# Building the level masks one step ahead instead of two in the chunk-inverse loop of a hybrid decoder layer

## The chip, the cores and the metric

The kernel runs on one core of a Trainium2 chip. The metric is the device time of one execution in microseconds (us), lower is better. TensorE is called PE in the profile, VectorE is DVE, ScalarE is ACT, GpSimd is POOL, and SyncE, which here only issues DMAs, is SP.

## What is computed

One layer of a decoder with three parallel mixers (a short gated convolution, native sparse attention, gated DeltaNet) and a gated ConvFFN, in float32, for 512 prompt tokens and 8 x 4 sample tokens. The change lies in the DeltaNet mixer. Its reference solves, for each chunk and each of 4 heads, a unit lower triangular system:

```python
low = jnp.where(tri_strict, jnp.einsum('nbhid,nbhjd->nbhij', kb, k) * decay, 0.0)
a_mat = low + jnp.eye(C)
u = triangular_solve(a_mat, v * beta[..., None], lower=True, unit_diagonal=True)
w = triangular_solve(a_mat, kb * jnp.exp(gc)[..., None], lower=True, unit_diagonal=True)
```

and then runs the state through the chunks one after the other:

```python
v_new = u_c - w_c @ S
o = (q_c * exp(g_c)) @ S + qk_c @ v_new
S = S * exp(g_last) + (k_c * exp(g_last - g_c)).T @ v_new
```

## The kernel before

Every engine runs its own straight list of instructions and meets the others only through semaphores: an instruction adds to one when it is done, and `wait_ge(sem, n)` holds the engine until the count is there. Each engine takes its list in order.

The layer is worked off in stages: the input projections, the DeltaNet mixer for the prompt and then for the samples, compression of the keys, attention, the output projection, and the ConvFFN, which is about half of the time. The DeltaNet stage of the prompt uses 4 chunks of 128 tokens. It first makes, for each chunk, the negated decayed Gram matrix of the 4 heads side by side ("nl", a 128x512 tile), and sets X and its transpose XT to the identity.

Then comes the loop of the change. It makes the inverse of each chunk's matrix by 7 levels of block doubling. `LEVELS` is the list of its 28 steps, level by level, and the 4 chunks within a level (line 375), so step m is level m // 4 of chunk m % 4. One step is a chain over three engines:

1. DVE, `masked(m)` (lines 1574 to 1578): CT = nl times the mask of the level, a 128x512 product in SBUF. It adds 1 to `l_ct`. There are two CT buffers, and from m = 2 on it waits until the first product of step m - 2 has read the old one.
2. PE, `first_product(m)` (lines 657 to 668): for each head, CT' X, 4 matmuls of 128x128 in float32. It waits for `l_ct` to reach m + 1.
3. ACT, line 1150: T1 = the product, copied from PSUM. Two buffers.
4. PE, `second_product(m)` (lines 670 to 682): for each head X' T1 and T1' X; 8 matmuls, and 4 in the last level (steps 24 to 27), where only XT is wanted.
5. DVE, line 1592: X and XT (one 128x1024 tile in PSUM and SBUF) get the second product added; 128x512 in the last level. It waits for the second product (`l_t2`) and adds 1 to `l_x`.

PE's order is first product of step m + 1, then second product of step m (lines 684 to 688):

```python
first_product(0)
for m in range(len(LEVELS)):
    if m + 1 < len(LEVELS):
        first_product(m + 1)
    second_product(m)
```

DVE's order is what the change touches: masks 0 and 1 ahead of the loop, and then, in turn m, the mask of step m + 2 and the addition of step m (lines 1580 to 1592). Once all 28 additions are done, PE goes on with transposes (line 534) for the chunk-by-chunk state recurrence (lines 699 to 728). SyncE waits in this time, at line 455, for the end of that recurrence (`q_y`), so it issues no transfer during the loop.

Of the kernel before, what the change touches and what calls it, by code (L numbers as in the profile page):

```python
# [128 lines left out]
def build(nc, A, O):  # L129
    ctx = ExitStack()  # L130
    with ctx:
# [114 lines left out]
        def of(n, t):  # L246

            return f"{n}{t}" if 0 < t < 4 else n
# [14 lines left out]
        def heads(w, n=P, parts=P):  # L263
            return W[w][0:parts, 0:GH * n].rearrange("p (h i) -> p h i", h=GH)
# [110 lines left out]
        LEVELS = [(s, t) for s in range(LV) for t in range(4)]  # L375
# [995 lines left out]
        def _(e):  # L1371
# [182 lines left out]
            def level_mask(s, n):  # L1554
                return cst[0:n, C_LEV + P * s:C_LEV + P * s + n].unsqueeze(1).broadcast_to([n, GH, n])
# [18 lines left out]
            def masked(m):  # L1574
                s, t = LEVELS[m]
                if m >= 2:
                    e.wait_ge(l_t1p, m - 1)
                e.tensor_tensor(heads(CT[m % 2]), heads(of("nl", t)), level_mask(s, P), ALU.mult).then_inc(l_ct, 1)

            e.wait_ge(r_low, 4)  # L1580
            masked(0)
            masked(1)
            for m in range(len(LEVELS)):
                s, t = LEVELS[m]
                if m + 2 < len(LEVELS):
                    masked(m + 2)
                e.wait_ge(l_t2, m + 1)
                if m >= 4:
                    e.wait_ge(l_x, m - 3)
                b = 512 * (2 + 2 * (m % 3))  # L1590
                x, y = (XX[t], ps[:, b:b + 1024]) if s < LV - 1 else (W[of("XT", t)], ps[:, b + 512:b + 1024])
                e.tensor_tensor(x, x, y, ALU.add).then_inc(l_x, 1)
# [448 lines left out]
```

## Time and profile before

| | us |
|---|---|
| median of 3 runs (3262.17 to 3264.2) | 3264.09 |
| the profiled execution, its own time | 3264.2 |
| its span, first to last instruction | 3262.4 |
| first matmul of the loop to its last addition | 689.35 to 764.69 |

The profile gives, per engine, the time in which it was executing an instruction. "PEclk" is the clock that was granted to TensorE as a share of 2.4 GHz; it has two levels, 1.0 (2.4 GHz) and 0.5 (1.2 GHz), and a value between them is a stretch that held both. A float32 matmul leaves two records in the trace, so the 12 matmuls of a full step are 24 records. The ends of matmuls are modelled; the start of the instruction on DVE or ACT that was waiting for them is a measured time, and is used for durations below.

### The profile page before, as it was taken

The page shows a single profiled execution, that of the slowest core. Times are in us where ns is not written, and L with a number is a line of the kernel's source. Part 1 is how long each engine was busy: PE and PEld are TensorE (multiplying, and loading weights), DVE is VectorE, ACT ScalarE, POOL GpSimd, SP SyncE. Part 2 cuts the span into 40 slices and gives each one's busy share as a digit, 9 for nine tenths or more (in the row PEclk, how much of TensorE's full clock was granted, in tenths as well). Part 3 has the DMA queues.
Part 4 walks back from the last instruction along what each step waited for, and adds up shares of the span by engine and source line. Part 5 has one row for each costly group of instructions (what it writes and reads, how often), then busy time and mean ns, then how long its engine had stood idle before and what let it go on. Part 6 is the DMA issues. An engine that isn't in the chain of part 4 may idle for free.

```text
span 3262.4 us, 53894 instructions
## 1 busy us (share of the span) xinstructions
PE 3033.3 (93%) x22233; PEld 2878.4 (88%) x22233; DVE 1279.7 (39%) x2017; ACT 741.7 (23%) x1097; POOL 154.1 (5%) x329
## 2 busy tenths in 40 slices
PE   7999999888799787649999999999999999999999
PEld 6999999887555566439999999999999999999999
DVE  5345232264100453342244543355434454245532
ACT  4122232312001341032232221222212222122221
POOL 3000000000000000001110000000000000000000
PEclk9999999989599686569999999999999999999999
DMA  5233222200231000113322223322233222322223
GB/s 204 89 101 90 76 81 82 99 21 2 99 120 52 1 1 1 52 36 105 114 95 84 87 80 87 97 87 87 76 88 97 90 84 80 93 92 85 89 80 127
DMA packets 97076, 261.77 MB, mean 80 GB/s; under 512 B 12338, under 2 KB 33618, under 8 KB 94722
## 3 DMA queue, kind: packets, MB, share of 16 engines
q1 hardware_dynamic: 92786, 243.91, 23.7%
q10 hardware_dynamic: 4032, 15.11, 1.4%
q8 instruction: 87, 1.43, 0.2%
q0 software_dynamic: 144, 1.11, 0.1%
q14 instruction: 27, 0.22, 0.0%
HBM read 247.78 MB, written 16.50 MB: 81 GB/s over the span
## 4 chain that ended last, share of the span: by engine, by line
PE 72%; DVE 4%; ACT 2%; issue 1%; DMA 0%; SPq 0%; DVEq 0%; ACTq 0%; PEldq 0%
PE ps L530 71%; PE ps L534 1%; DVE x_lo L1799 0%; DVE arena L1706 0%; DVE arena L1704 0%; DVE arena L1738 0%; DVE arena L1734 0%; DVE arena L1736 0%; DVE arena L1733 0%; DVE arena L1758 0%; ACT arena L1257 0%; ACT arena L1295 0%; DVE x_whole L1385 0%; DMA out_tail_g<-arena 0%; DVE x_lo L1389 0%
## 5 line engine op out<-in xcount | busy, mean ns | idle before, releaser
L530 PE MATMUL ps<-x_hi,w_hi 128*128 128x256 f32 (+1 forms) x4896 | 1021.6, 290 | 38.9 <-DVE w_lo L1394 28.2
L530 PE MATMUL ps<-x_hi,w_lo 128*128 128x256 f32 (+1 forms) x4896 | 1014.7, 288 | 0.0
L530 PE MATMUL ps<-x_lo,w_hi 128*128 128x256 f32 (+1 forms) x4896 | 1013.3, 288 | 0.0
L1394 DVE TENSOR_TENSOR w_lo<-w_whole,w_hi 128x1024 fp32r<-128x1024 f32 (+2 forms) x434 | 491.2, 1132 | 1317.8 <-ACT w_hi L1037 1308.6
L530 PEld LDWEIGHTS ps<-x_hi,w_hi 128*128 128x128 f32 x4896 | 794.3, 189 | 45.4 <-DVE w_lo L1394 18.4
L530 PEld LDWEIGHTS ps<-x_lo,w_hi 128*128 128x128 f32 x4896 | 793.5, 190 | 0.0
L1037 ACT ACTIVATE w_hi<-w_whole 128x1024 fp32r<-128x1024 f32 (+2 forms) x434 | 425.1, 980 | 1606.4 <-PE ps L530 1604.9
L530 PEld LDWEIGHTS ps<-x_hi,w_lo 128*128 128x128 f32 x4896 | 788.1, 188 | 0.0
L530 PE MATMUL ps<-arena 128*128 128x128 f32 (+17 forms) x2920 | 600.2, 366 | 98.2 <-DMA arena<-in_w1c 14.5
L530 PEld LDWEIGHTS ps<-arena 128*128 128x128 f32 (+6 forms) x2920 | 451.7, 222 | 226.2 <-issue 113.7
L530 PE MATMUL ps<-act_lo,w_hi 128*128 128x256 f32 (+1 forms) x1408 | 290.2, 287 | 0.0
L530 PE MATMUL ps<-act_hi,w_lo 128*128 128x256 f32 (+1 forms) x1408 | 290.0, 287 | 0.0
L530 PE MATMUL ps<-act_hi,w_hi 128*128 128x256 f32 (+1 forms) x1408 | 289.3, 286 | 0.0
L530 PEld LDWEIGHTS ps<-act_hi,w_hi 128*128 128x128 f32 x1408 | 225.2, 188 | 0.4
L530 PEld LDWEIGHTS ps<-act_lo,w_hi 128*128 128x128 f32 x1408 | 225.6, 189 | 0.0
L530 PEld LDWEIGHTS ps<-act_hi,w_lo 128*128 128x128 f32 x1408 | 225.2, 188 | 0.0
L1828 DVE SCALAR_TENSOR_TENSOR arena<-arena 128x560 f32<-128x560 f32 x176 | 141.1, 802 | 22.6 <-DVE arena L1825 5.5
L534 PE MATMUL ps<-arena 128*128 128x128 f32 (+10 forms) x401 | 61.7, 305 | 88.5 <-DVE arena L1734 28.6
L534 PEld LDWEIGHTS ps<-arena 128*128 128x128 f32 (+10 forms) x401 | 46.8, 155 | 108.2 <-DVE arena L1734 30.6
L1922 POOL COPY arena<-arena 128x2 f32 (+1 forms) x88 | 19.4, 221 | 1283.9 <-DVE arena L1819 1283.9
L1353 ACT ACTIVATE act_hi<-act_whole 128x544 f32 (+1 forms) x44 | 29.0, 659 | 213.7 <-DVE act_whole L1835 213.7
L1670 DVE SCALAR_TENSOR_TENSOR arena<-arena 128x302 f32<-128x302 f32 x1 | 0.5, 532 | 158.3 <-ACT arena L1002 158.3
(191 smaller groups left out, 1169.1 us busy)
## 6 DMA issues: line engine op xcount, KB each, us to landing
w_whole<-in_w_up SPq DMA_DIRECT2D x176, 512.0 KB, 3.8
w_whole<-in_w_proj SPq DMA_DIRECT2D x96, 512.0 KB, 3.7
w_whole<-in_w_dn SPq DMA_DIRECT2D x64, 384.0 KB, 3.1
w_whole<-in_w_dn SPq DMA_DIRECT2D x64, 320.0 KB, 2.9
w_whole<-in_w_o SPq DMA_DIRECT2D x32, 512.0 KB, 3.8
arena<-in_w1c SPq DMA_DIRECT2D x8, 1024.0 KB, 5.1
arena<-in_cache_kt SPq DMA_DIRECT2D x48, 128.0 KB, 2.4
arena<-in_x_t SPq DMA_DIRECT2D x4, 1088.0 KB, 10.8
```

Source lines behind the costliest of these rows:

```text
L530: return e.matmul(out, lhsT, rhs, start=start, stop=stop, skip_group_check=True)
L534: return e.transpose(out, in_, ident[0:n, 0:n])
L1037: e.activation(whi[h % 2][:, 0:n], raw[h % SLOTS][:, 0:n], ACT.Copy).then_inc(w_hi, 1)
L1353: e.activation(ahi[:, i], aw_, ACT.Copy).then_inc(act_hi, 1)
L1394: e.tensor_tensor(wlo[h % 2][:, 0:n], raw[h % SLOTS][:, 0:n], whi_f[h % 2][:, 0:n], ALU.subtract).then_inc(w_lo, 1)
L1670: e.scalar_tensor_tensor(out=kcT, in0=kcT, scalar=gain[:, G_K:G_K + 1], in1=crs, op0=ALU.mult, op1=ALU.mult).then_inc(c_dve, 1)
L1828: e.scalar_tensor_tensor(out=facc[q], in0=x[:, k:ROW3 - 2 + k], scalar=fw[:, u, k:k + 1], in1=facc[q], op0=ALU.mult, op1=ALU.add).then_inc ...
L1922: e.tensor_copy(tail[:, u, 0:2], fx[q][:, TP:TP + 2])
```

## The change

The mask of a step is issued one turn later: only mask 0 stands ahead of the loop, and turn m holds the mask of step m + 1 in place of the mask of step m + 2. All 28 masks are still made, with the same operands and semaphores.

```diff
             e.wait_ge(r_low, 4)
             masked(0)
-            masked(1)
             for m in range(len(LEVELS)):
                 s, t = LEVELS[m]
-                if m + 2 < len(LEVELS):
-                    masked(m + 2)
+                if m + 1 < len(LEVELS):
+                    masked(m + 1)
                 e.wait_ge(l_t2, m + 1)
                 if m >= 4:
                     e.wait_ge(l_x, m - 3)
```

## Rows read from the trace of the kernel before

**Rows 1.** The page: the span.

```profile
span 3262.4 us, 53894 instructions
```

**Rows 2.** Chain that ended last, 680 to 775 us: start, us, what.

```profile
689.35 67.92 PE ps L530 x584
...
757.29 0.04 DVE arena L1592
757.33 1.10 issue
758.43 0.70 DVE arena L1578
...
759.17 4.80 PE ps L530 x40
```

**Rows 3.** Group by form, 700 to 740 us: busy us, mean ns, idle before.

```profile
L530 PE MATMUL ps<-arena 128*128 128x128 f32 x360 | 40.4, 275 | 0.0
```

**Rows 4.** Timeline of the loop: start, us, what, [idle before and its releaser].

```profile
691.46 0.60 ACT L1150 ACTIVATE arena<-ps 128x512 f32<-128x512 f32 x1 [9.91 <-PE ps L530]
693.17 0.60 ACT L1150 ACTIVATE arena<-ps 128x512 f32<-128x512 f32 x1 [1.11 <-PE ps L530]
695.65 1.22 DVE L1592 TENSOR_TENSOR arena<-arena,ps 128x1024 f32<-128x1024 f32 x1 [3.50 <-PE ps L530]
...
701.01 1.22 DVE L1592 TENSOR_TENSOR arena<-arena,ps 128x1024 f32<-128x1024 f32 x1 [0.86 <-PE ps L530]
701.90 0.60 ACT L1150 ACTIVATE arena<-ps 128x512 f32<-128x512 f32 x1 [2.08 <-PE ps L530]
702.15 0.68 DVE L1578 TENSOR_TENSOR arena<-arena 128x512 f32<-128x512 f32 x1
```

**Rows 5.** Timeline of the last steps of the loop.

```profile
758.18 0.60 ACT L1150 ACTIVATE arena<-ps 128x512 f32<-128x512 f32 x1 [2.08 <-PE ps L530]
759.08 0.69 DVE L1592 TENSOR_TENSOR arena<-arena,ps 128x512 f32<-128x512 f32 x1
759.68 0.68 DVE L1578 TENSOR_TENSOR arena<-arena 128x512 f32<-128x512 f32 x1
760.37 0.60 ACT L1150 ACTIVATE arena<-ps 128x512 f32<-128x512 f32 x1 [1.58 <-PE ps L530]
761.26 0.69 DVE L1592 TENSOR_TENSOR arena<-arena,ps 128x512 f32<-128x512 f32 x1 [0.89 <-PE ps L530]
763.04 0.69 DVE L1592 TENSOR_TENSOR arena<-arena,ps 128x512 f32<-128x512 f32 x1 [1.10 <-PE ps L530]
764.00 0.69 DVE L1592 TENSOR_TENSOR arena<-arena,ps 128x512 f32<-128x512 f32 x1 [0.27 <-PE ps L530]
```

**Rows 6.** Short stretches: us; PE, PEld, DVE, ACT, POOL busy; PEclk; DMA.

```profile
669.60:671.30 1.70, 1.70 (x13) 1.70 (x12) 1.62 (x5) 0.46 (x1) 0.00 (x0) 0.71 0.00 0
673.00:674.70 1.70, 0.00 (x0) 0.00 (x0) 1.67 (x4) 0.00 (x0) 0.00 (x0) 0.79 0.00 0
679.80:681.50 1.70, 1.70 (x13) 1.70 (x12) 1.20 (x4) 1.06 (x2) 0.00 (x0) 0.70 0.00 0
693.40:695.10 1.70, 1.70 (x12) 1.70 (x12) 0.00 (x0) 0.36 (x1) 0.00 (x0) 0.69 0.00 0
768.20:769.90 1.70, 1.01 (x8) 0.82 (x8) 0.00 (x0) 0.60 (x1) 0.00 (x0) 0.90 0.00 0
771.60:773.30 1.70, 1.70 (x11) 1.70 (x11) 0.00 (x0) 0.00 (x0) 0.00 (x0) 0.60 0.00 0
```

**Rows 7.** Timeline of PE around those stretches, 664 to 775 us.

```profile
666.47 5.47 PE L530 MATMUL ps<-arena 128*128 128x128 f32 x32 [3.52 <-DVE arena L1552]
675.46 8.17 PE L530 MATMUL ps<-arena 128*128 128x128 f32 x48 [3.52 <-DVE arena L1552]
...
769.66 3.62 PE L530 MATMUL ps<-arena 128*128 128x128 f32 x16 [0.69 <-ACT arena L1156]
```

**Rows 8.** Waits of SyncE's queue, 640 to 830 us.

```profile
SPq L455 <- DVE arena L1608: 164.9, 1, 164.9
```

## The prediction

> **What bounds the kernel now.** I read the chain that ended last around the loop first, since the change alters the order on one engine only. There the loop is one unbroken piece of PE, 67.92 us from 689.35 us on, with no other engine in it until 757.29 [rows 2]. Then the groups inside the loop: between 700 and 740 us PE is busy with its first group for all of the 40 us and has 0.0 us of idle [rows 3], while DVE stands idle 0.86 us ahead of an addition, released by PE [rows 4]. So the loop is bound by PE. A full step takes (757.29 - 695.65) / 23 = 2.68 us, from the first addition to the twenty-fourth [rows 2, 4]; that is 12 matmuls of 0.223 us.
>
> The timeline then shows how close the other engines are. The addition starts at 701.01, the mask behind it at 702.15, 1.14 us later, and ends at 702.83 [rows 4]. At that time PE is still on the 8 matmuls of a second product that began at 701.90, when ACT got the first product; these end 2.68 us after 701.01, at 703.69, and only then does PE want this mask. The mask is thus made 0.86 us before it is needed. This is the cover that a mask has when it is issued two steps ahead.
>
> **The change, part by part.** Nothing is added or removed: 28 masks of 0.68 us, 28 additions, the same matmuls, and no DMA. SyncE stands in one wait of 164.9 us over the whole of the stage [rows 8], so no queue is passed. What moves is each mask from step 2 on: from ahead of addition m to behind it, in turn m + 1. Masks 0 and 1 come at the same time as before.
>
> *Which wait is new.* PE's list holds first product m + 1 ahead of second product m. With the new order, mask m + 1 stands behind addition m - 1, and that addition waits for second product m - 1, which is the one PE has just finished. So each time PE ends a second product it must wait for an addition and a mask before it may start the next first product. Behind that waiting instruction stands second product m, whose operand ACT has long copied, and behind that all of the rest. The mask's own waits (the CT buffer) are met long before.
>
> *The price of the wait.* The trace of before holds this very sequence once, in the chain at 757.29: addition starts, 1.10 + 0.04 = 1.14 us later the mask, 0.70 us of mask and 0.04 us of issue, and PE starts at 759.17. That is 1.88 us from the start of the addition to the first matmul [rows 2]. To it comes the start of a burst on an idle PE: there the 4 matmuls of a first product took from 759.17 to ACT's start at 760.37, 1.20 us, against 701.90 - 701.01 = 0.89 us for the same 4 in an unbroken stream [rows 2, 4, 5]. A restart costs 0.31 us.
>
> *The new period with the fast clock.* 1.88 + 2.68 + 0.31 = 4.87 us for a full step, against 2.68: 2.19 us more. There are 26 such waits, ahead of first products 2 to 27. From addition 0 to addition 23 they give 23 x 2.19 = 50.4 us. Step 24 has 8 matmuls in its burst: 1.88 + 1.79 + 0.31 = 3.98 us, against 759.08 - 757.29 = 1.79, so 2.19 more. Behind the short additions of the last level the mask can start after 759.68 - 759.08 = 0.60 us (0.69 us of addition, overlapped like the others), so steps 25 and 26 take 0.60 + 0.74 + 2.10 = 3.44 us each, against 2.18 and 1.78: 2.92 more together. Step 27 is 0.89 against 0.96. Sum: 50.4 + 2.19 + 2.92 - 0.07 = +55.4 us [rows 2, 5].
>
> *The clock.* PE would now be idle some 1.9 us in each 4.87. Is the clock still granted? In the trace the clock is at 1.2 GHz when the loop starts, and goes to 2.4 GHz at 695.10 - 0.38 x 1.70 = 694.45, 5.10 us after PE resumed at 689.35 [rows 2, 6]. Three more such starts: 666.47 to 670.59 (4.12 us), 675.46 to 680.82 (5.36), 769.66 to 772.96 (3.30) [rows 6, 7]. The mean of the four is 4.47 us. In the other direction: PE stopped at 671.94, and the clock had fallen by 673.0 + 0.58 x 1.70 = 673.99, 2.05 us later [rows 6, 7]; and it fell again at 769.56, after two short bursts with idle time around them. An idle time of about the new one's length is thus enough to lose the clock, at least sometimes.
>
> The Trainium skill, "TensorE: Matmul & The Clock Gate", section "Why this matters for your kernels", warns of a drop only for idle gaps that are longer than any this change makes; by it the sum would stay at +55.4 us. The fall at 673.99 speaks against it here.
>
> At 1.2 GHz, 4 matmuls take 693.17 - 691.46 = 1.71 us, and the restart costs 691.46 - 689.35 - 1.71 = 0.40 us [rows 2, 4]. A burst of 12 is then 5.53 us instead of 2.99: 2.54 more. If every burst were slow: 23 x 2.54 + 3 x (3.82 - 2.10) + (1.71 - 0.89) = 64.4 us on top, +119.8 us in all. That is the upper bound, 55.4 the lower one. Between them I choose by the four starts above: a slow burst has 3 x 1.71 = 5.13 us of matmuls, and the clock rises on average 4.47 us into it, at 87% of its work, and in one of four cases not within it. After a rise, one or two bursts may go fast until an idle time is caught again. I take two thirds of all work as slow: 0.67 x 64.4 = 43 us. This share is an estimate, and the weakest term of the sum.
>
> *What is late next.* PE waits for the last addition before its transposes, and the recurrence behind is a chain over all engines; nothing of it was waiting for something else, and SyncE's next transfers hang on its end. No later work has slack that the loop's delay could run into, so all of it reaches the end. The later stages see the clock in another phase; they hold short slow stretches already, and I allow 3 us either way.
>
> **Sum.** 3264.2 us (the profiled execution: 3262.4 of span [rows 1] and 1.8 around it; it is 0.1 above the median of 3264.09) + 55.4 + 43 = 3362.6, say 3362 us.
>
> **The rivals.**
>
> *The clock stays at 2.4 GHz.* Then +55.4, 3319.6 us. For it: the clock did not fall in the 0.7 us at 764, while PE waited for the last addition [rows 5]. Against it: 673.99. Chance 14%.
>
> *Almost every burst is slow.* +110 to +120, 3374 to 3384 us. For it: a slow burst is only just long enough for a rise. Against it: three of four rises came within 5.13 us. It shades into the forecast; chance 18%.
>
> *PE fills the gap with second product m.* This is the one that ends as not slower. If PE took the ready second product (8 matmuls, 1.79 us) while first product m + 1 waits, only 1.88 - 1.79 = 0.09 us of each wait would be left, 26 x 0.09 = 2.3 us. The chance hangs on PE passing over a waiting matmul. Against it: at 759.08 second product 24 was done and the copy for second product 25 had ended (758.18 + 0.60), yet PE began at 759.17 with first product 26, as ACT's read at 760.37, 1.20 us later, shows, and addition 25 came 0.89 us after that, at 761.26 [rows 2, 5]. PE kept its order. Chance 3%, with a time near 3266.
>
> *The change removes a wait.* The addition would come earlier where a mask stood ahead of it. But its idle time ends with PE in each row [rows 4, 5], so there is nothing to gain; for a faster kernel the later stages would have to win more than 55 us by their clock. Chance 1%.
>
> **The numbers.** The forecast, a clock that changes back and forth (+80 to +108), has 62%; almost all slow 18%; all fast 14%; filled gap 3%; faster 1%; the other 2% for something slower still, like a longer wait per step. About 0.2% (6.5 us) is what a measurement of this kernel tells from no change. Range: from 3338 (a quarter of the work slow: 55.4 + 16 + 3) to 3388 (all slow, and 4 us in the later stages); it leaves out the all-fast case, the filled gap, the faster case and the one slower still. Faster 0.01, same 0.04, slower 0.95.
>
> **What would show each step.** In the profile of after: idle time of PE in the loop, some 26 times 1.9 us, released by the mask line; additions 4.9 us apart where the clock is 1.0 and 7.4 us apart where it is 0.5; masks starting 1.14 us after an addition, none two ahead; the loop ending between 820 and 885 us from a start near 689; clock of the loop between 0.6 and 0.75 instead of 1.0 from 694.45 on. After the loop, the same distances as before. I would be wrong if the clock held through gaps of 1.9 us (then 43 us too high), if a burst rarely lasted to the rise (then 20 us too low), or if PE worked on the second product while it waits (then 96 us too high).

## The result: 86 us slower

| | before | after |
|---|---|---|
| median, us | 3263.13 (3260.69 to 3264.2, 4 runs) | 3349.51 (3345.74 to 3351.83, 4 runs) |
| profiled execution, span | 3262.4 | 3345.0 |
| first to last addition of the loop | 695.65 to 764.00 | 690.27 to 843.02 |

The ratio is 1.0265, with a 95% interval of 1.0247 to 1.0283. The forecast was +98 us (3362), the range 3338 to 3388; the measured 3349.51 is 12.5 us under the forecast.

The page of after has the same number of instructions. What differs from [rows 1] is the span and the clock: the tenth of the 40 slices, which holds the second half of the loop (753 to 836 us), has PEclk at 7 tenths, where the tenth slice of before has 9. The slices behind it are not at the same place in the two executions.

The page of after:

```profile
span 3345.0 us, 53894 instructions
PE   7999999866779788666999999999999999999999
PEclk9999999887769778558999999999999999999999
```

The clock on the page of before:

```profile
PEclk9999999989599686569999999999999999999999
```

In the chain that ended last, the unbroken PE piece of [rows 2] is gone. The chain of after, a part of the loop: start, us, what.

```profile
697.01 2.96 PE ps L530 x24
699.99 1.22 DVE arena L1591
701.21 0.61 DVE arena L1578
701.82 0.04 issue
701.87 4.59 PE ps L530 x24
...
725.77 0.04 DVE arena L1591
725.80 1.10 issue
726.91 0.69 DVE arena L1578
727.60 0.04 issue
727.65 2.96 PE ps L530 x24
```

Every burst of 24 records (12 matmuls) now ends in an addition (line 1591 in this kernel), then a mask (1578), and only then the next burst. From the start of the addition to PE it is 701.87 - 699.99 = 1.88 us, the price read from [rows 2]. Behind the two short additions of the last level the wait is 1.34 us. The bursts themselves come in two lengths, 2.96 us and up to 4.59 us.

The groups over the whole loop of after (686 to 844 us) show who releases whom; the last column is idle time ahead of the group. PE's first group had 0.0 us in [rows 3]; its idle time is now 48.7 us, all of it ended by the mask. (24 waits of 1.92 us and 2 of 1.38 behind the short additions make 48.8.)

```profile
L530 PE MATMUL ps<-arena 128*128 128x128 f32 x635 | 108.5, 347 | 48.7 <-DVE arena L1578 48.7
L1591 DVE TENSOR_TENSOR arena<-arena,ps 128x1024 f32<-128x1024 f32 (+1 forms) x28 | 32.0, 1144 | 110.9 <-PE ps L530 110.9
```

The timeline shows the two lengths of a step, additions 4.86 us apart or 6.49 us apart, against 2.68 in [rows 4], and the last addition:

```profile
690.27 1.22 DVE L1591 TENSOR_TENSOR arena<-arena,ps 128x1024 f32<-128x1024 f32 x1 [5.16 <-PE ps L530]
...
695.13 1.22 DVE L1591 TENSOR_TENSOR arena<-arena,ps 128x1024 f32<-128x1024 f32 x1 [3.04 <-PE ps L530]
...
699.99 1.22 DVE L1591 TENSOR_TENSOR arena<-arena,ps 128x1024 f32<-128x1024 f32 x1 [3.04 <-PE ps L530]
...
706.48 1.22 DVE L1591 TENSOR_TENSOR arena<-arena,ps 128x1024 f32<-128x1024 f32 x1 [4.67 <-PE ps L530]
...
843.02 0.69 DVE L1591 TENSOR_TENSOR arena<-arena,ps 128x512 f32<-128x512 f32 x1 [0.27 <-PE ps L530]
```

And short stretches of the same part (columns as in [rows 6]) show why: the granted clock falls after the idle time, and is back before the burst ends.

```profile
699.90:701.60 1.70, 0.05 (x1) 0.00 (x0) 1.61 (x2) 0.00 (x0) 0.00 (x0) 1.00 0.00 0
701.60:703.30 1.70, 1.43 (x7) 1.44 (x8) 0.21 (x1) 0.00 (x0) 0.00 (x0) 0.64 0.00 0
703.30:705.00 1.70, 1.70 (x10) 1.70 (x9) 0.00 (x0) 0.60 (x1) 0.00 (x0) 0.50 0.00 0
705.00:706.70 1.70, 1.44 (x11) 1.25 (x9) 0.22 (x1) 0.00 (x0) 0.00 (x0) 0.85 0.00 0
```

Of the 23 full steps, 6 take 4.86 us and 17 take 6.08 to 6.49 us. None takes the 7.41 us of a burst that is slow throughout.

**Where the 82.6 us of the two spans went.** The loop begins 4.79 us earlier (684.56 against 689.35): 2.25 us of it were there at the burst of 664.22 (666.47 in before), and in the next burst the clock was at 1.00 from 670 to 680 us, against 0.67. To the first addition it takes 5.71 us instead of 6.30, so 0.59 less. From the first to the last addition it takes 152.75 us instead of 68.35: +84.40. From there to the end it is 2501.98 us instead of 2498.4: +3.6. Sum: -4.79 - 0.59 + 84.40 + 3.6 = +82.6. Of the 84.40 us, 55.4 are the prediction's sum for the chain at the fast clock, and 29.0 are left for the clock; the first experiment measures the two apart. (By the medians the difference is 86.4 us: the profiled execution of after, 3346.79 us, is 2.7 under its median.)

### The profile page after: what moved, and what is told of

Read it like the earlier page. It is cut to its first block, busy times and chain, and to the rows that moved or that the text cites. A ratio compares the mean times of both kernels' runs of the same rounds, so it can differ in the third digit from the quotient of the medians.

```text
span 3345.0 us, 53894 instructions
## 1 busy us (share of the span) xinstructions
PE 3068.4 (92%) x22233; PEld 2907.8 (87%) x22233; DVE 1278.9 (38%) x2017; ACT 742.0 (22%) x1097; POOL 154.0 (5%) x329
## 4 chain that ended last, share of the span: by engine, by line
PE 71%; DVE 5%; ACT 2%; issue 1%; DMA 0%; SPq 0%; DVEq 0%; ACTq 0%; PEldq 0%
PE ps L530 70%; PE ps L534 1%; DVE arena L1578 1%; DVE x_lo L1798 0%; DVE arena L1705 0%; DVE arena L1703 0%; DVE arena L1733 0%; DVE arena L1737 0%; DVE arena L1732 0%; DVE arena L1735 0%; DVE arena L1757 0%; ACT arena L1257 0%; ACT arena L1295 0%; DVE x_whole L1385 0%; DMA out_tail_g<-arena 0%
## 5 line engine op out<-in xcount | busy, mean ns | idle before, releaser
L530 PEld LDWEIGHTS ps<-x_lo,w_hi 128*128 128x128 f32 x4896 | 792.7, 190 | 0.0
L530 PE MATMUL ps<-arena 128*128 128x128 f32 (+17 forms) x2920 | 636.0, 381 | 146.6 <-DVE arena L1578 54.2
L530 PEld LDWEIGHTS ps<-arena 128*128 128x128 f32 (+6 forms) x2920 | 481.8, 235 | 280.2 <-issue 113.5
L1591 DVE TENSOR_TENSOR arena<-arena,ps 128x1024 f32<-128x1024 f32 (+1 forms) x28 | 32.0, 1144 | 110.9 <-PE ps L530 110.9
```

The lines of the kernel that those rows point to most:

```text
L530: return e.matmul(out, lhsT, rhs, start=start, stop=stop, skip_group_check=True)
```

## Experiments

All are compared with runs of the kernel before on the same chip. The first four are versions of the changed kernel (before: 3262.94 us, 7 runs), the last three of the kernel before (3261.12 us, 18 runs). "..." in a diff marks lines left out.

### The clock by itself: PE kept busy in the wait

```diff
             def first_product(m):
                 s, t = LEVELS[m]
+                if m >= 2:
+                    e.wait_ge(l_t1c, m - 1)
+                    for _ in range(8):
+                        mm(out(m % 2, 0, P), ident, ident)
                 e.wait_ge(l_ct, m + 1)
...
-                if m >= 2:
-                    e.wait_ge(l_t1c, m - 1)
```

The wait for ACT's copy (`l_t1c`) moves ahead of the extra matmuls, which write where that copy has read.

> The changed kernel, and in each of the 26 waits for a mask PE runs 8 extra matmuls of 128x128 (1.79 us at the fast clock) whose products are overwritten at once, so that it isn't idle; the mask still comes when it did. Theory (wait chain of 1.88 us per step plus a clock that falls in the idle times and costs some 29 us more): the clock stays at 2.4 GHz in the loop, every full step takes 4.7 to 4.9 us, additions never 6.3 to 6.5 us apart; total 3263 + 55 = 3318 us, 3312 to 3322. Rival (the part above 55 us is not the clock's): the time stays at 3345 to 3352 us, or rises with the 208 matmuls added.

Measured: 3317.42 us (3311.39 to 3320.56), ratio 1.0162 (1.0145 to 1.018), 54.5 us over before and some 32 under the changed kernel, with 208 matmuls more. The loop, 700 to 760 us: the clock is 1.00 throughout, and PE is busy 58.33 us of 60.

```profile
700.00:760.00 60.00, 58.33 (x494) 55.85 (x493) 22.67 (x26) 7.16 (x12) 0.00 (x0) 1.00 0.00 1
```

Its timeline has the additions of all the full steps 4.86 us apart:

```profile
742.72 1.22 DVE L1593 TENSOR_TENSOR arena<-arena,ps 128x1024 f32<-128x1024 f32 x1 [3.04 <-PE ps L530]
...
747.58 1.22 DVE L1593 TENSOR_TENSOR arena<-arena,ps 128x1024 f32<-128x1024 f32 x1 [3.04 <-PE ps L530]
```

From the first addition (694.12) to the last (817.97) it is 123.85 us, 55.5 more than before; the prediction's term for the fast clock was 55.4. So the two parts are apart: the chain costs 55 us, the clock the rest. PE had hardly any idle time here, and a step still takes 4.86 us: the 0.31 us that the prediction calls the price of a restart on an idle PE are paid by a busy one too.

### PE's order by itself: pairs

```diff
-            first_product(0)
-            for m in range(len(LEVELS)):
-                if m + 1 < len(LEVELS):
-                    first_product(m + 1)
-                second_product(m)
+            for m in range(0, len(LEVELS), 2):
+                first_product(m)
+                first_product(m + 1)
+                second_product(m)
+                second_product(m + 1)
```

> The changed kernel with one change on PE alone: it works in pairs, first products m and m + 1, then second products m and m + 1; DVE's list is the changed one. Theory (the delay is there because a ready second product stands in PE's list behind the first product that waits for its mask): most of the wait is now filled by the 1.79 us of the other second product; a pair takes 1.88 + 1.82 + 2.99 = 6.69 us, 3.35 per step instead of 2.68, so + 26 x 0.67 = 17 us over the kernel before, 3277 to 3284 us, with the clock at 2.4 GHz. Rival (addition and mask on DVE bound the step, whatever PE's order): 3345 to 3352 us.

Measured: 3277.15 us (3275.01 to 3280.16), ratio 1.0044 (1.0028 to 1.0061): 14.2 us over before. DVE's list is word for word the slow one, and 72 us are gone; 29 of them are the clock, which is at 1.00 here from 700 to 760 us. A pair takes 752.99 - 746.34 = 6.65 us, and PE's idle time has shrunk to 0.63 us in a pair:

```profile
743.36 6.02 PE L530 MATMUL ps<-arena 128*128 128x128 f32 x48 [0.63 <-DVE arena L1578]
746.34 1.22 DVE L1591 TENSOR_TENSOR arena<-arena,ps 128x1024 f32<-128x1024 f32 x1 [3.04 <-PE ps L530]
...
750.01 6.02 PE L530 MATMUL ps<-arena 128*128 128x128 f32 x48 [0.63 <-DVE arena L1578]
...
752.99 1.22 DVE L1591 TENSOR_TENSOR arena<-arena,ps 128x1024 f32<-128x1024 f32 x1 [3.04 <-PE ps L530]
```

From first to last addition it is 777.62 - 693.17 = 84.45 us, +16.1 against the 17 expected. Addition and mask on DVE don't by themselves set the 4.87 us of a step; what costs is the ready second product that stands in line behind the waiting first product.

### A shorter wait: the mask between two halves of the addition

```diff
-                if m + 2 < len(LEVELS):
-                    masked(m + 2)
...
-                x, y = (XX[t], ps[:, b:b + 1024]) if s < LV - 1 else (W[of("XT", t)], ps[:, b + 512:b + 1024])
-                e.tensor_tensor(x, x, y, ALU.add).then_inc(l_x, 1)
+                if s < LV - 1:
+                    e.tensor_tensor(W[of("X", t)], W[of("X", t)], ps[:, b:b + 512], ALU.add)
+                if m + 2 < len(LEVELS):
+                    masked(m + 2)
+                e.tensor_tensor(W[of("XT", t)], W[of("XT", t)], ps[:, b + 512:b + 1024], ALU.add).then_inc(l_x, 1)
```

The diff is against the kernel before. Masks 0 and 1 stand ahead of the loop, and turn m has the mask of step m + 2 between its halves, which is the changed order with the mask moved up by half an addition.

> The changed kernel with each addition cut in two 128x512 halves and the mask issued between them, so that the mask stands behind 0.60 us of addition instead of 1.14. Theory of the chain: the wait shrinks to 0.60 + 0.74 = 1.34 us, a full step takes 4.33 us at the fast clock, in all +42 us over before, 3305 us. Theory of the clock: with 1.4 us idle instead of 1.9 it falls less often or not at all, so 3305 to 3315 us. Rival (the share of slow work doesn't depend on the length of the idle time): +42 + 29, 3334 us. Rival on the chain (DVE's two ops cost more than one and take the gain back): 3345 us.

Measured: 3303.83 us (3296.49 to 3305.87), ratio 1.0126 (1.0109 to 1.0143), 40.9 over before. The steps are 4.33 us, and the wait is 1.38 us of idle PE in the timeline:

```profile
742.89 0.69 DVE L1590 TENSOR_TENSOR arena<-arena,ps 128x512 f32<-128x512 f32 x1 [2.44 <-PE ps L530]
743.50 0.68 DVE L1578 TENSOR_TENSOR arena<-arena 128x512 f32<-128x512 f32 x1
744.10 0.68 DVE L1593 TENSOR_TENSOR arena<-arena,ps 128x512 f32<-128x512 f32 x1
744.24 2.94 PE L530 MATMUL ps<-arena 128*128 128x128 f32 x24 [1.38 <-DVE arena L1578]
...
747.22 0.69 DVE L1590 TENSOR_TENSOR arena<-arena,ps 128x512 f32<-128x512 f32 x1 [2.44 <-PE ps L530]
```

The clock is 1.00 from 700 to 760 us, with these waits in it:

```profile
700.00:760.00 60.00, 41.07 (x336) 38.56 (x336) 26.06 (x42) 8.36 (x14) 0.00 (x0) 1.00 0.00 1
```

Half a microsecond less of waiting saves 46 us. In the loop, from first to last addition, it is 109.5 us against the changed kernel's 152.75, so 43.2: 14.2 by the chain (24 x 0.54, and 1.2 in the last level) and 29.0 by the clock, which no longer falls. The profiled execution is the fastest of the four (3296.49 us); outside the loop it is 8.9 us shorter than the kernel before, which no edit explains, so that the median of +40.9 comes this near to the loop's +41.2 is in part luck.

### A longer wait: each mask twice

```diff
+                if m >= 2:
+                    e.tensor_tensor(heads(KB[m % 2]), heads(of("nl", t)), level_mask(s, P), ALU.mult)
                 e.tensor_tensor(heads(CT[m % 2]), heads(of("nl", t)), level_mask(s, P), ALU.mult).then_inc(l_ct, 1)
```

> The changed kernel with each mask from step 2 on computed twice, the first time into a tile that nobody reads. Theory: the wait grows by 0.60 us to 2.48 us, a full step at the fast clock is 5.47 us, 26 x 0.60 = 15.6 us more than the changed kernel by the chain alone, 3365 us; and longer idle times leave the clock low for more of the work, so 3366 to 3376 us. Rival (the mask's own time isn't on the path, only the order is): 3345 to 3352 us.

Measured: 3372.38 us (3369.22 to 3375.94), ratio 1.033 (1.0313 to 1.0348), 109.4 over before and 23 over the changed kernel. The full steps take 7.05 us at first and 6.82 to 6.84 from the sixth on; 6.83 is 5.47 for the chain, as worked out ahead of the run (its part at the fast clock wasn't measured by itself), and 1.36 of slow clock, in every step instead of in 17 of 23. The clock is 0.76 in 60 us of the loop:

```profile
749.72 1.22 DVE L1593 TENSOR_TENSOR arena<-arena,ps 128x1024 f32<-128x1024 f32 x1 [4.40 <-PE ps L530]
...
752.20 4.31 PE L530 MATMUL ps<-arena 128*128 128x128 f32 x24 [2.52 <-DVE arena L1580]
...
756.55 1.22 DVE L1593 TENSOR_TENSOR arena<-arena,ps 128x1024 f32<-128x1024 f32 x1 [4.40 <-PE ps L530]
...
700.00:760.00 60.00, 37.35 (x209) 35.64 (x208) 21.82 (x27) 4.78 (x8) 0.00 (x0) 0.76 0.00 1
```

From first to last addition it is 175.9 us, +107.5: 71.0 by the chain and 36.5 by the clock, against 29.0 in the changed kernel.

### The same load where the mask is two steps ahead

The edit is that of the run before, in the kernel before.

> The kernel before (masks two steps ahead) with each mask from step 2 on computed twice, the first time into a tile that nobody reads. Theory: two steps ahead a mask is ready 0.86 us before it is needed, so 0.60 us more is hidden in the full steps, which stay 2.68 us; only where the last level has short steps can it show. 3263 to 3265 us. Rival (DVE's work is on the path in the kernel before as well, and the change only moved it): + 26 x 0.60 = 15.6 us, 3279 us.

Measured: 3270.89 us (3261.2 to 3274.46), ratio 1.0027 (1.0016 to 1.0038): +9.8 us, so the theory's 3263 to 3265 us missed, and so did the rival's 3279. The profile divides it. From first to last addition it is 764.37 - 694.28 = 70.09 us, so +1.7 and not +15.6; with that the rival is out. The full steps take 2.73 us on average rather than 2.68, 2.68 and 2.78 by turns:

```profile
696.96 1.22 DVE L1594 TENSOR_TENSOR arena<-arena,ps 128x1024 f32<-128x1024 f32 x1 [0.26 <-PE ps L530]
...
699.74 1.22 DVE L1594 TENSOR_TENSOR arena<-arena,ps 128x1024 f32<-128x1024 f32 x1 [0.36 <-PE ps L530]
...
702.42 1.22 DVE L1594 TENSOR_TENSOR arena<-arena,ps 128x1024 f32<-128x1024 f32 x1 [0.26 <-PE ps L530]
```

The cover was thus a little under 0.60 us and not 0.86. The reading that fits: the 0.86 counted up to the time when DVE can read the end of a second product; PE wants the mask when its last matmul has gone in, which would be the 0.31 us of a restart earlier, and 0.86 - 0.31 = 0.55, so 0.05 us late in each step. Of the 9.1 us between the two profiled spans, 7.4 arise behind 1104 us, from the prompt's attention on, where no instruction differs: the sample's attention takes 224.6 us with a clock of 0.57, against 219.0 with 0.58. That the clock lies differently there when the stages ahead shift by some microseconds is likely, and wasn't tried by itself.

### The lesson used: PE kept busy in waits of the kernel before

```diff
                     if t >= 2:
+                        for _ in range(14):
+                            mm(out(6 if t == 2 else 2, 0, P), ident, ident)
                         e.wait_ge(r_low, t - 1)
...
+            e.wait_ge(r_exp, 3)
+            for _ in range(23):
+                mm(out(0, 0, P), ident, ident)
             first_product(0)
...
             nat(0, 0).then_inc(q_nat, 1)
+            for _ in range(8):
+                mm(out(2, 0, P), ident, ident)
             w_product(0)
```

> The kernel before with extra matmuls of 128x128, whose products are overwritten, in four waits of PE around the loop: 14, 14 and 23 ahead of and between the Gram products, 8 behind the loop. Theory (the clock falls in such waits, and each fall costs half of the 3.3 to 5.4 us that follow): the clock stays at 2.4 GHz from 660 to 800 us, the loop starts fast, and 2.0 + 2.7 + 2.5 + 1.6 = 8.9 us are saved: 3254 us. Rival (the slow stretches are covered by DVE, or the extra matmuls come in the way of the work behind them): 3260 to 3270 us.

Measured: 3254.42 us (3250.56 to 3263.88), ratio 0.9982 (0.9973 to 0.9991), 6.7 us less than before, where 8.9 were expected. The clock is 1.00 from 660 to 690 us, where it was 0.78, and also from 690 to 760, where it was 0.97. The first addition of the loop is at 686.55 instead of 695.65, 9.1 us earlier; 1.7 of these were there ahead of the first extra matmul (the burst before it starts at 652.89, against 654.60). The clock doesn't fall again until 792.7 us, short of the 800 that were expected; it is the same place in the work at which it falls in the kernel before, at 803.7.

```profile
660.00:690.00 30.00, 28.89 (x251) 28.13 (x250) 21.29 (x45) 4.66 (x9) 0.00 (x0) 1.00 0.00 1
690.00:760.00 70.00, 68.77 (x609) 68.01 (x608) 46.34 (x54) 15.04 (x26) 0.00 (x0) 1.00 0.01 1
```

Then the same in the prompt's attention, once per head:

```diff
             def turn(s):
                 h, i = ATT[s]
+                if i == 2:
+                    for _ in range(9):
+                        mm(bank(h % 2, P, P, P), ident, ident)
```

> The run before this one, and 9 more such matmuls once per head in the prompt's attention loop, where PE waits 2.5 us and the clock falls each time between 1128 and 1240 us (37 us at 1.2 GHz in all). Theory: the clock holds there too, at most half of the 37 us is saved, some of it lost to the softmax chain on DVE and ACT: 10 to 18 us less than the run before this one, 3236 to 3244 us. Rival (DVE and ACT set the pace of that loop): the same as the run before this one.

Measured: 3236.33 us (3232.66 to 3238.69), ratio 0.9921 (0.9908 to 0.9935): 24.8 us less than the kernel before and 18.1 less than the run before it, at the upper end of what was expected. This is the fastest version here. The prompt's attention takes 124 us at a clock of 0.98, where the kernel before has 137 at 0.87 and the run before this one 135 at 0.90:

```profile
1096.00:1220.00 124.00, 118.67 (x754) 94.63 (x752) 79.19 (x186) 58.53 (x191) 0.00 (x0) 0.98 0.00 1
1220.00:1432.00 212.00, 126.30 (x617) 97.54 (x616) 71.90 (x96) 40.69 (x63) 0.00 (x0) 0.60 0.10 30
```

The stretch behind it, the sample's attention, is 6 us shorter as well (212 against 218 in the run before this one), without an edit in it.

## Why the prediction was right, and what it mis-sized

**The bound and the cover.** That the loop was PE's alone, and that a mask two steps ahead costs nothing, held in kind: twice the mask cost 1.7 us in the loop. The size of the cover was overstated: 0.86 us, where the run with the doubled masks leaves a little under 0.60.

**The new wait.** Right in place and price: from addition to PE it is 1.88 us 24 times and 1.34 us twice, with PE's idle time released by the mask line. The run with PE kept busy measured 55.5 us for a term of 55.4, and the shorter wait moved it as the same sum says (42 expected and 41.2 in the trace, from the first half addition at 690.99 to the last addition at 800.53, less 68.35). Only the name of the 0.31 us was wrong, as the run with the extra matmuls shows: they don't come from PE being idle.

**The rival of the filled gap.** PE kept its order, as [rows 5] had it, and all of the chain's cost hangs on that: with the second products paired in PE's list, most of it was gone. The Trainium skill, "TensorE: Matmul & The Clock Gate", section "Step-by-step: what each phase is for", says that matmuls stay in program order and that only weight loads are pulled ahead; the traces agree, with 1.9 us of idle PE in front of a ready second product.

**The clock.** This is the term that was mis-sized: "I take two thirds of all work as slow", 43 us, where 29.0 were measured, 45% of the 64.4 us of an all slow loop. The estimate took the time from PE's start to the rise of the clock as slow from its first matmul on. That doesn't hold at one of its own four starts: at 666.47 the clock was still at 1.00 after 3.52 us of idle PE, and fell at 666.20 + 0.56 x 1.70 = 667.15, so it was slow for 3.44 us and not for 4.12. The kernel before, columns as in [rows 6]:

```profile
664.50:666.20 1.70, 0.00 (x0) 0.00 (x0) 1.70 (x4) 0.00 (x0) 0.00 (x0) 1.00 0.00 0
666.20:667.90 1.70, 1.43 (x9) 1.44 (x10) 0.21 (x1) 0.00 (x0) 0.00 (x0) 0.78 0.00 0
```

In the changed kernel it is so at each of the 18 falls of the loop: PE starts its burst at 2.4 GHz, and the clock falls 0.1 to 1.5 us after the start. For the burst of 701.87 it falls near 701.6 + 0.28 x 1.70 = 702.1 us and is back at about 705.0 + 0.30 x 1.70 = 705.5, so at most 1.62 us (6.49 - 4.87) of the 2.54 of a slow burst is paid; and 6 of 23 full bursts went fast throughout. The prediction named the share as its weakest term, and it was. Two of its signs missed with it: no additions were 7.4 us apart, and the clock of the loop was 0.81 in its first half and 0.76 in its second, above the 0.6 to 0.75 that were named. The case "almost every burst slow" didn't come even with the longer wait, where 57% was paid.

**The total.** It missed by 13.1 us (3362.6 - 3349.51): 14.0 too many for the clock and 5.4 by which the loop's first addition came earlier, less 3.6 in the later stages and 2.7 by which the median of after lies above its profiled execution. The last three terms are chance and nearly cancel.

**The rival with a clock that holds.** It is out for a wait of 1.9 us and right for one of 1.4. The Trainium skill's section "Why this matters for your kernels" on the same page ties the drop to idle gaps longer than all of these; the run with the mask between the halves agrees with it, the changed kernel doesn't, and the measurement decides.

**The later stages.** Expected within 3 us, +3.6 in the profile of after. From the last addition to the end, the run with the doubled masks in the kernel before had 8.7 us more than before and the run with the mask between the halves 4.2 us less, so the allowance was too small.

## What to carry to other kernels

On an engine that takes its list in order, count how far ahead of its need each small piece is issued: moving one piece behind one other instruction cost not its own 0.68 us but an addition, a mask and the 0.31 us until a new burst can be read, 2.19 us a step. When the wait is on TensorE, price it twice, once at the fast clock and once for the clock, and test the second part by filling the wait with matmuls that nobody reads. The same filler, put into waits that a kernel has anyway, gave 0.8% here.

## What the runs showed of the hardware

The clock's answer to idle time is steep. With 1.38 us idle in each 4.33 us, the clock stayed at 2.4 GHz in the loop. With 1.92 us idle in each 4.87, it fell in 17 of 23 steps, which then took 1.2 to 1.6 us longer, and with 2.52 us idle every full step was 1.35 us or more above the 5.47 that the chain accounts for. Whether the length of one wait decides or its share of the step, these runs don't show, since both moved together. And 208 matmuls more made a kernel 32 us faster, since they cost nothing in the wait and kept the clock.
